# The first feed-forward norm moved into the products behind it, with two modulation accumulators used by turns

### What does this kernel compute?

```python
x = x + merged @ w_o[layer]

hf = rms_norm(x, g_ffn[layer]) @ w_ffn_in[layer]
x = x + (jax.nn.silu(hf[..., :D_FF]) * hf[..., D_FF:]) @ w_ffn_out[layer]
...
sc = jax.nn.silu(c)
mod = sc @ w_ada[l] + b_ada[l]
```

### What does the change do?

x is no longer scaled before the feed-forward products. It is turned as it is, a column group at a time, three of the four groups while `w_o` still runs; the gain is applied on the turned copy. The scale of a token row, known later, goes into silu (its `scale`) and into the product with the up half. The modulation accumulator gets a second buffer, used by turns, in place of the room of `xn`; its sum over partitions comes after a group's third piece rather than its first, behind a wait for `ffn_lo`, and the bias at the fourth. The loops of the feed-forward stage are written for two groups at a time. GpSimd stores a finished modulation row after all eight loads of the next split are issued, not after the fourth.

```diff
@@ -202,7 +202,7 @@
     adaraw = at("adaraw", [P, 2, 2, 1024], F32, A)
-    adaacc = at("adaacc", [P, 1024], F32, A + 16 * K)
+    adaacc = at("adaacc", [P, 2, 1024], F32, A + 24 * K)
     modrow = at("modrow", [1, 1024], F32, A + 20 * K)
@@ -442,16 +442,15 @@
                     ada_piece(a, j, False)
-                    if j == 3:
-                        ada_row_out(a)
-                        ada_row_in(a)
+                ada_row_out(a)
+                ada_row_in(a)
             for k, part in enumerate((0, 1, 3, 4)):
...

-            pool.wait_ge(sem("xn_done"), 8 * 4)
+            pool.wait_ge(sem("xn_done"), 8 * 3)
             pool.dma_start(x_d, x[:].rearrange("p k n -> p (k n)")).then_inc(sem("x_st"), 16)
@@ -463,7 +462,7 @@
             pool.dma_start(x[:].rearrange("p k n -> p (k n)"), x_d).then_inc(sem("x_back"), 16)
-            pool.wait_ge(sem("xn_done"), 8 * 5)
+            pool.wait_ge(sem("xn_done"), 8 * 4)
             pool.dma_start(keysT[:], t["keys"]).then_inc(sem("keys_in"), 16)
@@ -639,25 +638,35 @@
             nc.scalar.activation(cs[:], cs[:], ACT.Silu).then_inc(sem("cs_done"), 1)
+            def ffn_fold_hi(g):
+                act.wait_ge(piece_used, 4 * Q_WO + 13 + g)
+                fold_hi(FOLD_FFN + g, hTh, 4 * g)
+
             for n in range(16):
                 q, s = divmod(4 * Q_WO + n, 4)
-                if n < 15:
-                    round_piece(q + 1, s)
+                round_piece(q + 1, s)
                 if n == 0:
...
                     squares(2, n // 4 - 1, x)
+                if n >= 13:
+                    ffn_fold_hi(n - 13)
             act.wait_ge(sem("wo_out"), 4)
             squares(2, 3, x)
-            norm(2, x, FOLD_FFN, hTh, (Q_FFN, 3))
-
+            act.wait_ge(sem("ms_done"), 3)
+            nc.scalar.activation(rstd[:, 0, :], ssum[:], ACT.Sqrt).then_inc(sem("root_done"), 1)
+            ffn_fold_hi(3)

...
                 act.wait_ge(piece_used, 4 * Q_FFN + 4 if isinstance(g, int) else 12 * g + 4 * Q_FFN)
-                if not isinstance(g, int):
+                if isinstance(g, int):
+                    act.wait_ge(sem("rstd_done"), 3)
+                else:
                     act.wait_ge(sem("ffn_product"), g)
-                nc.scalar.activation(gact[:], pair(0), ACT.Silu).then_inc(sem("silu"), 1)
+                for k in range(TOK):
+                    ins = nc.scalar.activation(gact[:, k, :], ps[:, k, :], ACT.Silu, scale=rstd[:, 1, k:k + 1])
+                ins.then_inc(sem("silu"), 1)

@@ -1144,9 +1153,10 @@

-            def ada_piece(a, j, first):
+            def ada_piece(a, j, u, first):

                 dve.wait_ge(ADA_IN[j % 2], 64 * a + 16 * (j // 2 + 1))
+                acc = adaacc[:, u]
                 for k in range(2):
@@ -1154,9 +1164,9 @@
                     if m == 0:
-                        ins = V.tensor_scalar(adaacc[:], src, col, None, ALU.mult)
+                        ins = V.tensor_scalar(acc, src, col, None, ALU.mult)
                     else:
-                        ins = V.scalar_tensor_tensor(adaacc[:], src, col, adaacc[:], ALU.mult, ALU.add)
+                        ins = V.scalar_tensor_tensor(acc, src, col, acc, ALU.mult, ALU.add)
                     ins.then_inc(sem("ada_sum"), 1)
@@ -1169,6 +1179,15 @@
                                     modrow[0:1, 512 * k:512 * k + 512], ALU.add).then_inc(sem("modrow"), 1)
+
+            def ffn_fold(g):
+                f = FOLD_FFN + g
+                fold_ready(f, f + 1)
+                for k in range(4):
+                    kt = 4 * g + k
+                    ins = V.tensor_scalar(fold[:, f % 2, k], quarters(fold_bank(f))[:, k],
+                                          cols[:, C_GFFN + kt:C_GFFN + kt + 1], None, ALU.mult)
+                ins.then_inc(sem("fold_t"), 1)

@@ -1180,21 +1199,27 @@
                     V.tensor_tensor(xc, xc, pair(2 * (c % 2)), ALU.add).then_inc(sem("wo_out"), 1)
-                if n < 15:
-                    rest_piece(q + 1, s)
+                rest_piece(q + 1, s)
                 if n == 0:
                     fold_merged(3)
+                if n >= 13:
+                    fold_lo(FOLD_FFN + n - 13, (hTl, hTh), 4 * (n - 13))
+                if n in (6, 10, 14):
+                    ffn_fold(n // 4 - 1)
                 if n % 2 == 0:
-                    ada_piece(0, n // 2, True)
+                    ada_piece(0, n // 2, 0, True)
+            ffn_fold(3)
             stats(2)
-            ada_row(0, 6)
-            folds(2, FOLD_FFN, C_GFFN, None, between=lambda g: rest_piece(Q_FFN, 3) if g == 0 else None)
+            fold_lo(FOLD_FFN + 3, (hTl, hTh), 12)

...
                 dve.wait_ge(piece_used, 4 * Q_FFN + 8 if isinstance(g, int) and g == 0 else 12 * g + (4 * Q_FFN + 4))
-                V.tensor_tensor(fact[:], gact[:], pair(2), ALU.mult).then_inc(sem("ffn_product"), 1)
+                for k in range(TOK):
+                    ins = V.scalar_tensor_tensor(fact[:, k, :], ps[:, 2 + k, :], rstd[:, 1, k:k + 1], gact[:, k, :],
+                                                 ALU.mult, ALU.mult)
+                ins.then_inc(sem("ffn_product"), 1)

@@ -1212,21 +1237,25 @@
                 rest_piece(q + 1, s)
-                ada_piece(1, j, False)
+                if j == 1:
+                    ada_row(0, 6)
+                ada_piece(1, j, 1, False)
             ffn_mul(0)
-            with dve.Fori(0, FF_GROUPS - 1) as b:
-                for j in range(12):
-                    if j >= 8:
-                        ffn_down(b, j - 8, 12 * b + (4 * Q_FFN + 8 + j + 1))
-                    rest_piece(3 * b + (Q_FFN + 3 + j // 4), j % 4)
-                    if j == 1:
-                        ffn_lo(b)
-                    if j == 7:
-                        ffn_mul(b + 1)
-                    if j == 0:
-                        ada_row(b + 1, 4)
-                    if j < 8:
-                        ada_piece(b + 2, j, False)
+            with dve.Fori(0, (FF_GROUPS - 1) // 2) as m:
+                for u in range(2):
+                    b = 2 * m + u
+                    for j in range(12):
+                        if j >= 8:
+                            ffn_down(b, j - 8, 12 * b + (4 * Q_FFN + 8 + j + 1))
+                        rest_piece(3 * b + (Q_FFN + 3 + j // 4), j % 4)
+                        if j == 1:
+                            ffn_lo(b)
+                        if j == 7:
+                            ffn_mul(b + 1)
+                        if j == 3:
+                            ada_row(b + 1, 4)
+                        if j < 8:
+                            ada_piece(b + 2, j, u, False)
             ffn_lo(FF_GROUPS - 1)
@@ -1657,7 +1686,7 @@
             def norm_turn(f0, g, src, u):
-                pe.wait_ge(sem("xn_done"), 8 * u + 2 * g + 2)
+                pe.wait_ge(sem("xn_done"), 8 * (u if u < 2 else u - 1) + 2 * g + 2)
                 fold_turn(f0 + g, lambda k, m: src[:, m, P * (4 * g + k):P * (4 * g + k) + P])
@@ -1788,12 +1817,19 @@

-            def ada_sum(a, b):
+            def ada_sum(a, b, u):
                 pe.wait_ge(sem("ada_sum"), 16 * a + 16)
                 for k in range(2):
-                    ins = T.matmul(ps[0:1, b + k, :], ones[:, 0:1], adaacc[:, 512 * k:512 * k + 512],
+                    ins = T.matmul(ps[0:1, b + k, :], ones[:, 0:1], adaacc[:, u, 512 * k:512 * k + 512],
                                    start=True, stop=True)
                 ins.then_inc(sem("ada_mm"), 1)
+
+            def ffn_in_turn(g):
+
+                pe.wait_ge(sem("wo_out"), g + 1)
+                if g == 0:
+                    pe.wait_ge(sem("gated"), 12)
+                fold_turn(FOLD_FFN + g, lambda k, m: x[:, m, P * (4 * g + k):P * (4 * g + k) + P])

@@ -1807,9 +1843,8 @@
                     merged_turn(3)
-            pe.wait_ge(sem("gated"), 12)
-            ada_sum(0, 6)
-            pe.wait_ge(sem("modrow"), 2)
+                if n in (5, 9, 13):
+                    ffn_in_turn(n // 4 - 1)

@@ -1822,34 +1857,47 @@

-            normed_quad(FOLD_FFN, xn, 2, Q_FFN, 0)
+            for s in range(4):
+                pe.wait_ge(sem("fold_lo"), FOLD_FFN + s + 1)
+                wide_piece(Q_FFN, s, 0)
+                if s == 0:
+                    ffn_in_turn(3)
+                if s == 1:
+                    pe.wait_ge(sem("fold_t"), FOLD_FFN + 3)
+                    ada_sum(0, 6, 0)
+            pe.wait_ge(sem("wo_out"), 4)
             for s in range(4):
                 wide_piece(Q_FFN + 1, s, 2)
+            pe.wait_ge(sem("modrow"), 2)
             pe.wait_ge(sem("fold_t"), FOLD_MIX2)
-            with pe.Fori(0, FF_GROUPS - 1) as b:
-                for j in range(12):
-                    q, s = 3 * b + (Q_FFN + 2 + j // 4), j % 4
-                    if j == 0:
-                        pe.wait_ge(sem("silu"), b + 1)
-                        pe.wait_ge(sem("x_sum"), 4 * b + 1)
-                    if j == 4:
```

(38 more changed lines are left out.)

### Where does the old version spend its time?

One profiled execution on the slowest core, in us unless ns is written; L12 is line 12 of the kernel. 1 busy time (PEld: TensorE's weight loads), 2 busy tenths in 40 slices (PEclk: granted clock), 3 DMA queues, 4 the chain that ended last, 5 costly groups with the idle time before them and its releaser, 6 DMA issues.

```text
span 3534.7 us, 42013 instructions
## 1 busy us (share of the span) xinstructions
PE 3435.3 (97%) x15760; PEld 2831.7 (80%) x15760; DVE 2234.6 (63%) x2038; ACT 1402.0 (40%) x1080; POOL 489.3 (14%) x287
## 2 busy tenths in 40 slices
PE   7999999999999999989998999999999999999997
PEld 6888887877887888778877888888888888888886
DVE  5674545777887888755565494444666655555555
ACT  6334343443333333343454334444333333333332
POOL 2000003300000000000000088664000000000000
PEclk9999999999999999999999999999999999999999
DMA  6555556768887788644444455777666565555552
GB/s 245 187 190 193 182 193 218 298 252 315 308 327 296 297 322 313 240 168 153 157 174 171 172 209 211 241 232 267 226 227 228 198 226 202 201 199 200 199 200 94
DMA packets 149670, 789.00 MB, mean 223 GB/s; under 512 B 14440, under 2 KB 48104, under 8 KB 62404
## 3 DMA queue, kind: packets, MB, share of 16 engines
q1 hardware_dynamic: 86796, 611.14, 47.3%
q0 software_dynamic: 25472, 145.12, 11.3%
q10 hardware_dynamic: 37312, 31.46, 2.8%
HBM read 751.96 MB, written 35.71 MB: 223 GB/s over the span
## 4 chain that ended last, share of the span: by engine, by line
PE 91%; DVE 3%; ACT 3%; issue 2%; DMA 1%; POOL 0%; DVEq 0%; SPq 0%; POOLq 0%; ACTq 0%
PE ps L1622 28%; PE ps L1624 28%; PE ps L1623 28%; PE ps L1650 2%; ACT hi L517 2%; PE ps L2066 2%; PE ps L1794 1%; DVE y L1552 1%; DVE lo L931 0%; DVE adaacc L1159 0%; DMA adaraw<-in_w_ada 0%; PE ps L1754 0%; PE ps L1731 0%; ACT gst L527 0%; PE ps L1891 0%
## 5 line engine op out<-in xcount | busy, mean ns | idle before, releaser
L517 ACT CAST hi<-raw 128x2048 fp32r<-128x2048 f32 x576 | 1099.6, 1910 | 1878.3 <-PE ps L1624 1878.3
L931 DVE TENSOR_TENSOR lo<-raw,hi 128x2048 fp32r<-128x2048 f32 x496 | 1135.8, 2292 | 894.8 <-ACT hi L517 891.0
L1622 PE MATMUL ps<-hi,hTh 128*128 128x512 f32 x3008 | 1190.2, 396 | 3.8 <-DVE hTl L939 3.8
L1624 PE MATMUL ps<-hi,hTl 128*128 128x512 f32 x3008 | 1173.7, 390 | 0.0
L1623 PE MATMUL ps<-lo,hTh 128*128 128x512 f32 x3008 | 1172.9, 390 | 0.0
L1622 PEld LDWEIGHTS ps<-hi,hTh 128*128 128x128 f32 x3008 | 566.8, 188 | 126.6 <-issue 9.5
L1624 PEld LDWEIGHTS ps<-hi,hTl 128*128 128x128 f32 x3008 | 565.8, 188 | 119.5
L1623 PEld LDWEIGHTS ps<-lo,hTh 128*128 128x128 f32 x3008 | 566.8, 188 | 113.3
L1622 PE MATMUL ps<-hi,pactTh 128*128 128x512 f32 x1024 | 402.9, 394 | 7.5 <-DVE pactTl L1545 4.6
L381 POOL TENSOR_TENSOR lo<-raw,hi 128x2048 fp32r<-128x2048 f32 x80 | 372.7, 4659 | 266.8 <-ACT hi L517 266.8
L1624 PE MATMUL ps<-hi,pactTl 128*128 128x512 f32 x1024 | 399.8, 390 | 0.0
(11 more groups left out here) (318 smaller groups left out, 2255.3 us busy)
## 6 DMA issues: line engine op xcount, KB each, us to landing
raw<-in_w_peer SPq DMA_DIRECT2D x256, 1024.0 KB, 4.8
raw<-in_w_ffn SPq DMA_DIRECT2D x132, 1024.0 KB, 6.2
adaraw<-in_w_ada POOLq DMA_DIRECT2D x96, 1024.0 KB, 6.4
raw<-in_w_first SPq DMA_DIRECT2D x88, 1024.0 KB, 4.8
raw<-in_w_second SPq DMA_DIRECT2D x72, 1024.0 KB, 4.8
raw<-in_w_merge SPq DMA_DIRECT2D x28, 1024.0 KB, 6.1
w_scratch<-wst ACTq DMA_DIRECT2D x32, 512.0 KB, 3.3
wc<-w_scratch POOLq DMA_DIRECT2D x32, 512.0 KB, 4.8
```

The source lines that it names most:

```text
L517: nc.scalar.copy(hi[:, s, :], raw[:, s, :]).then_inc(hi_done, 1)
L931: V.tensor_tensor(lo[:, s, :], raw[:, s, :], hi[:, s, :].bitcast(F32), ALU.subtract).then_inc(lo_done, 1)
L1622: T.matmul(out, th[stat], hi[:, s, cut], start=start, stop=False)
L1624: return T.matmul(out, tl[stat], hi[:, s, cut], start=False, stop=stop)
```

### What were the times without the change?

| | us |
|---|---|
| median of three runs | 3536.23 |
| the runs | 3531.9 to 3537.1 |
| the profiled execution's own time | 3536.39 |
| its span in the profile | 3534.7 |
| TensorE matmul, busy | 3435.3 (97%) |
| VectorE, busy | 2234.6 (63%) |
| ScalarE, busy | 1402.0 (40%) |
| GpSimd, busy | 489.3 (14%) |

### Faster or slower?

Run time stayed within half a per cent, down by 0.25%.

| | us |
|---|---|
| before, median of 14 runs | 3535.39 (3531.53 to 3537.1) |
| after, median of 14 runs | 3525.45 (3522.35 to 3532.66) |
| ratio after / before, 95% interval | 0.9975 [0.9968, 0.9982] |
| span of the profiled execution, before and after | 3534.7 and 3522.5 |

The account below looks back on a forecast made before the run. TensorE bounds the kernel, saturated in the feed-forward loop; at most 14.4 us can be won at the seam, less some 2 to 4 us given back, leaving 11 to 12 us: 3524.5 us, between 3518 and 3533.

Parts of the forecast that it names:

- the seam: Between w_o and the feed-forward loop: the only place to gain, TensorE idle 6.8 us of 30 and 5.2 of 51.
- The granted clock of that stretch: At the seam, clock 0.89 and 0.97: no reason to fall once the first gate piece starts directly behind w_o.
- the waits for the first sums and their bias: At the seam, among TensorE's waits: first modulation sums 6.7 us in two, their bias 3.1 us.
- 14.4 us: Two seam stretches: 295 matmuls at the loop's pace need 66.6 us instead of 81; at most 14.4 us won.
- 2 to 4 us given back in the first group: Loop's first group: VectorE late, TensorE waits some 2 to 4 us for the product or the turned product's rest.
- The forecast saw the store between two splits: First group: two splits follow each other without a pause, the store between them; no separate size given.
- The forecast's strongest way to a slower kernel: Ten loop groups: sum waits for the turned product's rest, about 2 us each, ending near 3544 us; slower 0.07.

### Why was the prediction right, and which term was too small?

The forecast was 3524.5 us, 11 to 12 us of gain; measured were 3525.45 us and a gain of 9.9 us.

**What bounds, and where the change can act.** The forecast put the whole gain at the seam between w_o and the feed-forward loop, since TensorE is saturated in the loop. That held: in the loop TensorE is busy 68.00 of 68.00 us in both kernels, and the seam's first stretch, 727 to 757 us, went from 23.2 to 29.8 us of TensorE work in 30 us. The granted clock of that stretch rose from 0.89 to 1.00, as forecast; the engine no longer stands idle between w_o and the first gate piece. The Trainium skill, page "TensorE: Matmul & The Clock Gate", says in its section "What's actually happening" that throttled is the default state and activity releases the throttle. The traces of these two kernels agree: the clock is 0.99 and 1.00 in the loop's full stretches and in the full first stretch of the kernel after, and 0.89 to 0.97 in the stretches of the seam with 5 to 7 us of idle time. Not every idle time lowered it: with the store put back behind the fourth load, the stretch from 757 to 808 us had 3.2 us of idle time at 1.00.

**The main cause.** Deferring the norm makes the kernel faster. Beside the products VectorE accumulates the modulation vector in splits of eight pieces; with the scaled copy out of the path it can begin the second split at 751.3 us instead of 762.4. In both kernels this split, some 42 us long up to the first product of silu and the up half, holds TensorE in the loop's first group, and so the 11.1 us become a gain of about 10 us. With the norm deferred and the loop's modulation left as it was, the split began 9.8 us earlier than before, the sum behind it came 9.5 us earlier, and the kernel took 3526.7 us, 0.9969 [0.9957, 0.9982] of the time before: the whole gain. With the modulation rearranged and the norm left as it was, it took 3536.5 us, 0.9998 [0.9989, 1.0008]: nothing. Nor is the fuller first stretch with its higher clock the gain by itself: with the norm alone deferred TensorE came to the sum sooner and waited for it longer, 7.1 us instead of 5.2.

The forecast did not separate the two halves, and it reckoned from TensorE's idle time and clock, where VectorE's start of the second split is what set the gain. It counted the waits for the first sums and their bias, 6.7 and 3.1 us, among what lay at the seam; with the modulation alone rearranged they are replaced by waits around the turns of the scaled copy (6.5 and 2.4 us) and for the rest of the turned product (3.0 us).

**The term that was too small.** The forecast took 14.4 us as the most that could be won, TensorE's time in two stretches of the seam less what their matmuls need at the loop's pace, and allowed for 2 to 4 us given back in the first group. TensorE waits 5.8 us there, 4.9 for the rest of the turned product and 0.9 for the product, and the clock of that stretch fell from 0.97 to 0.95. With 5.8 us in its place the forecast's sum gives 8.6 us, where the medians say 9.9 and the traces 10.5. So the 14.4 us were too low, too. They price 32 matmuls of turns and eight of sums at the loop's 0.226 us each, 9.0 us in all; in the traces a turn of eight takes 0.9 us and a sum of four 1.8 us at full clock, 7.2 us in all. With these the bound is about 16.2 us, an estimate, and 10.4 us are left. Both terms were too small by some 2 us or more, and in the difference they partly cancel: that 11 to 12 us came so near to 9.9 is in part luck.

The forecast saw the store between two splits, but did not price it. It holds the third split's first load back by some 3.6 us, until 791.4 us; the load lands at 799.4, and VectorE stands still for 3.4 us with the rest of the turned product queued behind this piece. With the store put back behind the fourth load, VectorE did not stand still there and the two waits were 3.2 us instead of 5.8, but the kernel took 3610.0 us, since in the loop's groups the next loads then went out late. With the modulation pieces of the loop two places later the wait for the rest was gone (TensorE busy 50.7 of 51 us in that stretch), but the kernel took 3532.5 us, since VectorE's additions to x came late in every group.

**The rival that did not come.** The forecast's strongest way to a slower kernel was a wait of about 2 us for the rest of the turned product in each of ten groups, some 20 us. In the kernel after, a sum waits for it once, the 4.9 us of the first group. Behind that VectorE has the rest ready just in time, as in the second group, where it ends at 874.8 us and the sum begins at 875.6. The margin there is 0.8 us.

**The scale inside silu and the product.** The forecast left it out of its sum, rightly. Silu takes two instructions of 682 ns where it took one of 1028 ns, the product two of 743 ns where it took one of 1212 ns, 0.3 us more for each, and in the steady groups TensorE stays busy 68.00 of 68.00 us. The Trainium skill, page "ScalarE: Activation LUTs", section "What ACT_TABLE_LOAD costs", gives 186 ns + 0.833 ns an element for an activation with immediate operands and some 93 ns for each per-partition operand: 1039 and 706 ns, an estimate from that page within 4% of these rows.

### What carries over to other kernels?

When a wait vanishes, ask which chain ended behind it: here waits of 9.8 us together could be removed without any gain, because the engine that was late was VectorE, and it was late in starting. A scale for each row of a matmul's input can be put into what reads the output; that took the whole statistics of a norm out of the path here, at 0.3 us an operation. And a change of order made for the first pass of a loop must be priced in each pass: modulation pieces two places later took the first group's waits from 5.8 us to 0.3, and the kernel was still 7 us slower than the full change, as each pass of the loop paid for it.

### What did the hardware show that was not expected?

A store of 4 KB is no small matter when an engine waits for it between large loads. Its median from issue to landing is 4.6 us where it stands behind the fourth load of a split and 7.2 us where it stands behind the eighth. First the kernel before, then the kernel after (size of one, us to landing):

```profile
mod_scratch<-modrow POOLq DMA_DIRECT2D x12, 4.0 KB, 4.6
```

```profile
mod_scratch<-modrow POOLq DMA_DIRECT2D x12, 4.0 KB, 7.2
```

The norm is not what makes the difference: with it deferred and the store behind the fourth load the median was 4.6 us, with the old norm and the store behind the eighth 7.8 us. In the first group of the kernel after the DMA engines are busy for 0.92 of the time (757 to 808 us), and the 1 MB load issued behind the store took 7.9 us where the median of such loads is 5.8 us. The Trainium skill, page "DMA: Bandwidth & Descriptors", section "Issuing engines are not separate DMA queues", says that transfers of all issuing engines run on the same 16 DMA engines and interleave; the rows agree as far as they go, but no run here varied the load of the DMA engines by itself.
